# Three down units in halves at the end of each FFN branch, two square buffers, and output scaling behind the root

## The diff under test

At the end of each FFN branch three down units instead of two run in halves: for a = 0 in the order 5, 7, 6, and for a = 1 in the order 6, 7, 5. The split weights of unit 5 lie in columns of the h buffer that are dead by then, so that unit 7 takes the ring slot that unit 3 leaves and is split by GpSimd, not by ScalarE and VectorE; unit 6 is split last. The squares of halves alternate between the two halves of sqb, and wait for the addition two back instead of one. For a = 1 the output scaling moves behind the root of the sum; on the token-mixing borders five of its eight tiles are scaled between the squares of x. The weight part that ScalarE copies for unit n + 1 on those borders is moved to other steps, and the sums over x (`sum_even`) come at earlier steps of TensorE's products.

```diff
 SPLIT = list(range(MOD_U, U_ALL))
+ORDER = list(SPLIT)
+for _s in (0, 2):
+    _n = U_FFN[_s] + 2 * GRP_U - MOD_U
+    ORDER[_n - 2:_n] = [SPLIT[_n - 1], SPLIT[_n - 2]]
 MOD_T = 3 * KT
...
         NEXT = lambda g: (MOD_U, U_C, U_FFN[2])[(g + 1) % 3]
-        UP = lambda g, u: PARTS * (7 * (g // 3) + (0, 1, 4)[g % 3] + u)
+        UP = lambda g, u: PARTS * (5 * (g // 3) + (0, 1, 3)[g % 3] + u)
...
             return (first_loaded if first(l, n) else signals[l].loaded)[slot(l, n)]
+
+        third = h2[:, :, 0:6, HALF:HALF + 2 * P]
         def split_ap(l, n, words):
...
                                 .then_inc(sig.split_done, 1)
+
+                    def split_third(n):
+
+                        pool.wait_ge(arrival(l, n), use(n))
+                        pool.wait_ge(sig.unit_done, UD(DOWNS(0 if n < U_C else 2) - 1))
+                        src = slot_ap(l, n, GF_T * P)
+                        rows = ((0, 2, 2 * P), (2, 4, 2 * P), (4, 5, 2 * P), (5, 6, P))
+                        for a, b, w in rows:
+                            part = src[:, 2 * P * a:2 * P * a + (b - a) * w].rearrange("p (r c) -> p r c", c=w)
+                            nc.gpsimd.tensor_scalar(third[:, 0, a:b, 0:w], part, 1.0, 1.0, ALU.mult, ALU.mult)\
+                                .then_inc(sig.pool_hi, 1)
+                        for q, (a, b, w) in enumerate(rows):
+                            part = src[:, 2 * P * a:2 * P * a + (b - a) * w].rearrange("p (r c) -> p r c", c=w)
+                            pool.wait_ge(sig.pool_hi, ORDER.index(n) * PARTS + q + 1)
+                            nc.gpsimd.tensor_tensor(third[:, 1, a:b, 0:w], part, third[:, 0, a:b, 0:w].bitcast(FP),
+                                                    ALU.subtract).then_inc(sig.split_done, 1)
                     def elsewhere():
...
                                 split(n + u, GF_T * P)
-                            with pool.Fori(0, KT // 2 - 1 - grp) as i:
-                                for u in range(2):
-                                    split(n + 2 + u, GF_T * P, i)
-                            if grp:
-                                split(n + KT - 2, GF_T * P)
-                                elsewhere()
+                            if grp == 0:
+                                with pool.Fori(0, KT // 2 - 1) as i:
+                                    for u in range(2):
+                                        split(n + 2 + u, GF_T * P, i)
+                            else:
+                                for u in range(2, 5):
+                                    split(n + u, GF_T * P)
+                                split_third(n + 5)
+                                split(n + 7, GF_T * P, early=n + 3)
+                                split(n + 6, GF_T * P)
                         if s == 0:
...
                                 up_part(base[1], w[1], b, 0, k)
-                                if b * KT + k in (7, 9, 11, 13):
+                                if b * KT + k in (5, 7, 8, 10):
                                     for e in range(2):
-                                        sum_even(g, 1, b * KT + k - 7 + e)
+                                        sum_even(g, 1, 2 * (5, 7, 8, 10).index(b * KT + k) + e)
                         for k in range(KT):
...
                     def exit(g):
-                        n = DOWNS(g) + KT - 2
-                        base = [claim(n), half(n + 1)]
-                        w = [split_ap(l, n + u, GF_T * P).rearrange("p s (f c) -> p s f c", f=GF_T) for u in range(2)]
+                        n = DOWNS(g)
+                        w = {u: split_ap(l, n + u, GF_T * P).rearrange("p s (f c) -> p s f c", f=GF_T) for u in (6, 7)}
                         def part(u, a, k):
-                            c = base[u] + a * BANK
-                            return three_pass(ps[:, c:c + HALF], (w[u][:, 0, k, :], w[u][:, 1, k, :]),
+                            c = (half(n + u) if u < 7 else 6 * BANK) + a * BANK
+                            ws = [w[u][:, v, k, :] if u > 5 else third[:, v, k // 2, k % 2 * P:(k % 2 + 1) * P]
+                                  for v in range(2)]
+                            return three_pass(ps[:, c:c + HALF], ws,
                                               [a2[:, p, k, COLS[a]] for p in range(2)], k == 0, k == GF_T - 1)
-                        for u in range(2):
-                            if u:
-                                claim(n + 1)
+                        for u in HALVES[0]:
+                            pe.wait_ge(sig.split_done, SD(l, n + u))
+                            pe.wait_ge(sig.unit_evac, EV(n + (3 if u != 6 else 4)))
                             for k in range(GF_T):
                                 last = part(u, 0, k)
                             last.then_inc(half_done, 1)
                         for k in range(GF_T):
-                            last = part(0, 1, k)
+                            last = part(6, 1, k)
                             if k == 4:
                                 sum_odd(g, 0)
                         last.then_inc(sig.unit_done, 1)
                         for k in range(GF_T):
-                            last = part(1, 1, k)
+                            last = part(7, 1, k)
                             if k == GF_T - 1:
                                 last.then_inc(sig.unit_done, 1)
-                            if g < LAST and k in (2, 4, 6, 8):
+                            if g < LAST and k in (2, 5, 8, 10):
                                 for e in range(2):
-                                    sum_even(g, 0, k - 2 + e)
+                                    sum_even(g, 0, 2 * (2, 5, 8, 10).index(k) + e)
+                        for k in range(GF_T):
+                            last = part(5, 1, k)
+                        last.then_inc(sig.unit_done, 1)
                         if g == LAST:
...
-                        act.wait_ge(acc_add, SQ(g, k, a or 0) - 1)
-                        fn(sqb[:, cols], yT[:, k, cols], ACT.Square).then_inc(sq_ready, 1)
+                            act.wait_ge(sig.unit_evac, EV(DOWNS(g) + (k if a is None else 5 + HALVES[1].index(k))))
+                        level = SQ(g, k, a or 0)
+                        act.wait_ge(acc_add, level - (1 if a is None or (k, a) == (0 if g % 3 == 1 else 5, 0) else 2))
+                        fn(sqb[:, cols if a is None else COLS[level % 2]], yT[:, k, cols], ACT.Square).then_inc(sq_ready, 1)
                     def scale(g, k, a):
...
                         else:
-                            for k in range(KT - 3):
+                            for k in range(5):
                                 square(g, k, None)
                                 scale(g, k, None)
-                            for q in range(PARTS):
-                                weight_upper(l, DOWNS(g) + KT - 1, GF_T * P, q)
-                            square(g, 5, None)
-                            scale(g, 5, None)
                             ln_exp()
-                            for k in (6, 7):
+                            square(g, 5, 0)
+                            scale(g, 5, 0)
+                            for k in (7, 6):
                                 square(g, k, 0)
                         root_half(g, 0, 0)
-                        for k in (6, 7):
+                        for k in ((6, 7) if g % 3 == 1 else (7, 6)):
                             scale(g, k, 0)
                         if g == LAST:
-                            for k in (6, 7):
+                            for k in HALVES[1]:
                                 square(g, k, 1)
...
                                 weight_upper(ln, n, SLOT_W, k - 2)
+                            elif g % 3 == 1 and k in (4, 6):
+                                weight_upper(ln, n + 1, SLOT_W, k // 2 - 2)
                         root_half(g, 0, 1)
                         for k in range(KT):
                             upper(HR(g, 0, k), s, k, 0)
                             if g % 3 == 1:
                                 square(g, k, 1)
-                                scale(g, k, 1)
-                            elif k in (1, 3):
-                                square(g, 6 + k // 2, 1)
-                                scale(g, 6 + k // 2, 1)
-                            if 3 <= k < 7:
-                                weight_upper(ln, n + 1, SLOT_W, k - 3)
+                                if k in (1, 3):
+                                    weight_upper(ln, n + 1, SLOT_W, 2 + k // 2)
+                            else:
+                                if k in (1, 3, 5):
+                                    square(g, HALVES[1][k // 2], 1)
+                                if 3 <= k < 7:
+                                    weight_upper(ln, n + 1, SLOT_W, k - 3)
                         root_half(g, 1, 0)
+                        late = range(KT) if g % 3 == 1 else HALVES[1]
+                        for k in late[0:3]:
```

(100 more changed lines are left out.)

3 lines of the change are left out of this document (removed).

## The computation

```python
def rmsnorm(x, w):
    xf = x.astype(jnp.float32)
    y = xf * lax.rsqrt(jnp.mean(xf * xf, axis=-1, keepdims=True) + EPS)
    return (y * w.astype(jnp.float32)).astype(x.dtype)

def modulate(h, shift, scale):
    return h * (1 + scale[:, None]) + shift[:, None]

def swiglu(h, w1, w3, w2):
    return (jax.nn.silu(h @ w1) * (h @ w3)) @ w2

def half_ffn(x, j, s):
    h = modulate(rmsnorm(x, g[2 * s]), mod[:, 3 * s], mod[:, 3 * s + 1])
    y = swiglu(h, p['ffn_w1'][l, j], p['ffn_w3'][l, j], p['ffn_w2'][l, j])
    return x + 0.5 * mod[:, 3 * s + 2][:, None] * rmsnorm(y, g[2 * s + 1])

def layer(x, p, l, mod, ctx):
    x = half_ffn(x, 0, 0)
    h = modulate(rmsnorm(x, g[2]), mod[:, 3], mod[:, 4])
    y, new = token_mixing(h, p, l, ctx)
    x = x + mod[:, 5][:, None] * rmsnorm(y, g[3])
    x = half_ffn(x, 1, 2)
    return x, new
```

## The kernel as it stood

| what | value |
|---|---|
| median of 3 runs | 3068.55 us (3067.97 to 3069.54) |
| profiled execution's own time | 3073.15 us |
| its span | 3071.4 us |
| granted TensorE clock, mean | 0.968 |
| PE busy | 2869.0 us, 93% |
| DVE, POOL, ACT busy | 48%, 47%, 20% |
| chain that ended last: PE, DVE, ACT, POOL | 84%, 6%, 3%, 2% |
| first FFN border: evictions of the first halves of units 6 and 7 begin at | 519.88 and 524.73 us |
| TensorE waiting for h from VectorE, whole span | 48.8 us in 28 waits, the longest 3.8 us |
| TensorE waiting for GpSimd's split weights, whole span | 18.5 us in 10 waits |

### Its profile

The page is one execution under the profiler, slowest core; times in us unless marked ns, Lnnn a source line. Parts: engine busy times, 40 slices in busy tenths (PEclk is TensorE's granted clock), DMA queues, the critical chain, the costliest instruction groups (busy, mean ns, idle before and its releaser), DMA issues.

```text
span 3071.4 us, 49021 instructions
## 1 busy us (share of the span) xinstructions
PE 2869.0 (93%) x19812; PEld 2767.1 (90%) x19812; DVE 1472.5 (48%) x2270; ACT 619.2 (20%) x1163; POOL 1441.4 (47%) x1460
## 2 busy tenths in 40 slices
PE   6999999898888799999989999999988897999997
PEld 3999999888888689999979999989888786999997
DVE  4673663634646577311177627555455556110113
ACT  2010012323214521000241000142232245100012
POOL 2677664333232256655526766614332230656553
PEclk9999999999899899999999999999998897999999
DMA  7333342211002034222224334322110210212211
GB/s 278 124 143 129 128 146 95 97 61 45 32 32 107 30 125 154 98 82 73 71 83 155 134 115 144 118 86 108 46 47 30 90 49 28 82 61 83 79 62 65
DMA packets 57823, 285.43 MB, mean 93 GB/s; under 512 B 6160, under 2 KB 14224, under 8 KB 39376
## 3 DMA queue, kind: packets, MB, share of 16 engines
q1 hardware_dynamic: 50464, 262.84, 24.4%
q10 hardware_dynamic: 7216, 20.60, 1.8%
HBM read 273.45 MB, written 9.97 MB: 92 GB/s over the span
## 4 chain that ended last, share of the span: by engine, by line
PE 84%; DVE 6%; ACT 3%; issue 3%; POOL 2%; DMA 1%; DVEq 1%; ACTq 0%; SPq 0%; POOLq 0%
PE ps L597 25%; PE ps L598 25%; PE ps L599 24%; ACT arena L1126 2%; PE ps L912 2%; PE ps L642 1%; POOL wsplit L543 1%; PE ps L875 1%; PE ps L855 1%; PE ps L895 1%; DMA first_raw<-in_w_mod 1%; DVE arena L1620 1%; PE ps L919 1%; PE ps L890 1%; DVE h L1627 1%
## 5 line engine op out<-in xcount | busy, mean ns | idle before, releaser
L597 PE MATMUL ps<-h,wsplit 128*128 128x320 f32 (+1 forms) x3488 | 1111.8, 319 | 72.6 <-DVE h L1627 48.8
L538 POOL TENSOR_SCALAR wsplit<-raw 128x512 fp32r<-128x512 f32 (+2 forms) x728 | 429.0, 616 | 1589.3 <-PE ps L599 769.4
L598 PE MATMUL ps<-h,wsplit 128*128 128x320 f32 (+1 forms) x3488 | 1092.9, 313 | 0.0
L599 PE MATMUL ps<-h,wsplit 128*128 128x320 f32 (+1 forms) x3488 | 1092.6, 313 | 0.0
L543 POOL TENSOR_TENSOR wsplit<-raw,wsplit 128x512 fp32r<-128x512 f32 (+2 forms) x728 | 1018.6, 1429 | 0.0
L597 PEld LDWEIGHTS ps<-h,wsplit 128*128 128x128 f32 (+1 forms) x3488 | 667.9, 191 | 95.2 <-DVE h L1627 33.5
L598 PEld LDWEIGHTS ps<-h,wsplit 128*128 128x128 f32 (+1 forms) x3488 | 668.7, 192 | 1.7
L599 PEld LDWEIGHTS ps<-h,wsplit 128*128 128x128 f32 (+1 forms) x3488 | 667.8, 191 | 0.0
L597 PE MATMUL ps<-hidden,wsplit 128*128 128x320 f32 x1408 | 439.2, 312 | 2.0 <-POOL wsplit L543 2.0
L599 PE MATMUL ps<-hidden,wsplit 128*128 128x320 f32 x1408 | 435.1, 309 | 0.0
L598 PE MATMUL ps<-hidden,wsplit 128*128 128x320 f32 x1408 | 435.1, 309 | 0.0
(11 more groups left out here) (182 smaller groups left out, 2633.7 us busy)
## 6 DMA issues: line engine op xcount, KB each, us to landing
raw<-in_w SPq DMA_DIRECT2D x88, 1024.0 KB, 5.1
raw<-in_w SPq DMA_DIRECT2D x64, 704.0 KB, 4.2
arena<-in_w_cols SPq DMA_DIRECT2D x60, 512.0 KB, 3.5
tile_b<-in_w_cols SPq DMA_DIRECT2D x60, 512.0 KB, 3.5
raw<-in_w_in SPq DMA_DIRECT2D x30, 1024.0 KB, 4.8
first_raw<-in_w_mod SPq DMA_DIRECT2D x12, 1024.0 KB, 4.9
raw<-in_w_out SPq DMA_DIRECT2D x8, 768.0 KB, 4.2
spill<-xT ACTq DMA_DIRECT2D x2, 2560.0 KB, 8.1
```

The costliest lines, as they stand in the source:

```text
L538: nc.gpsimd.tensor_scalar(w[:, 0, at], src[:, at], 1.0, 1.0, ALU.mult, ALU.mult)\
L597: mm(out, w[0], x[0], start=first, stop=False)
L598: mm(out, w[0], x[1], start=False, stop=False)
L599: return mm(out, w[1], x[0], start=False, stop=last)
```

## Forecast, written ahead of the run

TensorE sets the time, waiting for h that VectorE and ScalarE make in turns; only its idle time can go. Gains of 16, 12 to 13 and 1.5 us, summed as 30 to 31, give 3038 us, between 3023 and 3053.

## Measured

New time over old: 0.9861, so faster.

The changed kernel takes 3026.82 us (median of 4 runs, 3024.29 to 3027.58) against 3069.05 us (4 runs, 3067.97 to 3069.77) for the kernel before: ratio 0.9861, 95% interval [0.9844, 0.9878], 42.2 us faster. Some 2.3 us of the 48.9 lie ahead of the first border. They are there by 100 us, where the first weights arrive, and other runs of both kernels vary by as much at that point.

What follows compares the result with a forecast made beforehand.

Steps and rivals of the forecast that it cites:

- the new pace: Token-mixing borders: with two square buffers and no scaling, VectorE bounds one tile's turn, 1.7 to 2 us instead of 3.48.
- the token-mixing term: Two token-mixing borders: some 6 of 8 tiles of h gain 1.5 us; about 8 us per border, 16 us.
- the late scaling: Token-mixing borders: the scaling taken out of the loop comes back behind the root and takes 1 to 2 us.
- The clock: Token-mixing borders: TensorE at clock 0.50, busy 12.77 of 20 us, needs about as much as VectorE's 1.7 to 2 us.
- The FFN exits: Three FFN borders: half a unit more, 4.8 us, covers the first norm; about 4 us each, 12 to 13 us.
- the last h of the first half: FFN borders: it binds TensorE once the 3.34 us wait goes, and moves up by about 4 us.
- the cost that the prediction had named: FFN borders, later wait of 2.35 us: three scalings stand ahead of ScalarE's evictions, against sums that come earlier.
- The later wait for h: FFN borders: the wait of 2.35 us stays about as it is.
- The end: End of the last branch: the first half's norm is done early, gaining 1.5 us.
- The way to no gain: Four FFN exits: GpSimd splits three units, late by up to 8 us each; 3070 us; within 0.2% 0.04, slower 0.03.

## Afterwards

### Why the prediction was right in direction and range, and too small by a quarter

The prediction put 30 to 31 us on the change and 3038 us on the kernel, with a range of 3023 to 3053; the kernel takes 3026.8, 42.2 us less than before. (Its terms, 16, 12 to 13 and 1.5 us, add up to 29.5 to 30.5.)

**The main cause.** On the two token-mixing borders the first half of h came at one tile in up to 3.48 us (one such step is called a turn here), since VectorE added the squares of tile k - 3 behind a pass that waited for ScalarE's tile k - 2, while ScalarE could not square tile k - 2 before that addition. So pass, addition, square, scaling, weight part and next tile ran one after another. In the changed kernel the addition stands one tile earlier, two buffers take the squares and the scaling is out, and a turn takes 1.59 us, all of it VectorE's own work. The change of these borders alone, with the FFN exits as before, took 3036.7 us, 33 us less than the kernel before, in four runs that lie 14 us apart; in the trace the two stretches fell from 183.1 and 185.6 us to 167.4 and 167.7.

**Moving the addition is enough to open the ring.** The prediction put the new pace down to two square buffers and to the scaling being out, and did not name the addition. Moving the addition one tile earlier in the kernel before, with one buffer and with the scaling in the loop, gave 16.5 us (3053.3), and 20.6 us in the two stretches. In the changed kernel, going back to one buffer gave 3030.7 us, 3.9 more, with turns still 1.58 us; putting the scaling back into the loop gave 3028.5, 1.7 more, within the spread of the runs. With one buffer and the addition put back one tile, the time rose to 3045.0 and the turns to 2.3 and 2.8 us. Each edit opens a link of the same ring, so their gains don't add up. The second buffer alone, with the addition left where it was, was not run: by the waits in the code it should open the same link, so the prediction's reason may hold too, and the runs do not decide it. How the 13 us between the moved addition alone and the whole token-mixing part divide over the buffers, the scaling and the moved weight parts was not measured edit by edit.

**The step that failed: the size of the token-mixing term.** It said that 6 of 8 tiles gain 1.5 us each, since a turn (one tile of h) becomes 1.7 to 2 us and TensorE at clock 0.50 needs about as much, and that the late scaling takes 1 to 2 us: 8 us per border. Measured were 15.8 and 18.3: ahead of the first tile of h 1.7 and 3.2, from the first to the last tile 11.3 and 11.3, and behind it 2.8 and 3.7 us (each stretch cut at the starts of VectorE's passes for these two tiles, before less after). Three parts of the term were short:
- From the first to the last tile of h it took 21.0 us on the first of these borders (1052.48 to 1073.50) and then 9.8 (1044.56 to 1054.31), 11.3 us less, where the prediction had 9. The last two turns, in which VectorE has no new tile to begin, went from 3.48 to 0.99 us. The turns ahead of them take 1.59 (the first 1.42): two of VectorE's passes and an addition start 0.59, 0.40 and 0.60 us apart, so their sum of 1.59 could have been read from the trace of before, where the durations overlap.
- The clock was taken as given. It was 0.50 because TensorE stood, 7.2 of 20 us; with h at the new pace the first 10 us of the ring ran at 0.83 and what followed at 1.00, and with spare matmuls in the waits of the kernel before a window that had 0.50 showed 1.00. In that last run the part behind the last tile of h was 1.7 and 2.5 us shorter than before, so more than half of the 2.8 and 3.7 us there can be the clock's. The Trainium skill, "TensorE: Matmul & The Clock Gate", section "Loop structure matters more than you think", says that the loop nest decides whether matmuls stay at the high clock; the run with spare matmuls in the waits agrees, with 1.00 in the window that had 0.50.
- Behind the loop only a cost of 1 to 2 us for the late scaling was counted. That cost is not refuted: with the scaling put back into the loop the part behind the last tile of h was 1.2 us shorter, but the loop took 2.5 us longer. The gain there, and the first half's squares, were left out of the sum. TensorE waited 1.6 and 2.0 us for those squares before and not at all after.

**The clock was not the main cause.** With spare matmuls in the waits of the kernel before, the clock in the middle of the ring was 1.00 and the turn still 3.49 us; the kernel took 3068.2 us, no different from 3069.7. Only the products behind the ring were 1.5 and 2.5 us faster.

**The FFN exits came near the forecast, in part by another way.** The prediction gave 4 us to each of three, 12 to 13 in all, since half a unit more covers the first norm and the last h of the first half binds TensorE then. Measured were 3.2, 4.5 and 3.1 us, 10.8 in all. On the first of them TensorE's first wait went from 3.34 to 0.30 us, as forecast, and short waits of 0.44 and 0.45 for later tiles remain. Counted from the last whole eviction ahead of the exit, the last h of the first half came 4.6 us earlier, but TensorE did not wait for it. It waited for ScalarE's eviction behind it, 3.50 us instead of 1.57, the cost that the prediction had named (three scalings stand ahead of it), and went on from there 2.5 us earlier. The later wait for h was to stay and went from 2.35 to 1.65 us. The last 1.4 of the 3.2 us came behind that wait, where the same products ran at clock 1.00 instead of 0.90. So the size of this term is partly luck.

**The end** was to give 1.5 us and gave 0.6: the first half's norm is done early, but the last unit's square and addition still lie behind the last product, and the final sum waits 2.2 us instead of 2.8.

**The way to no gain did not occur.** GpSimd, which now splits the third unit as well, was to come late by up to 8 us at each exit. TensorE waited for it 18.4 us in all, and 18.5 in the kernel before.

### What to carry to other kernels

Where two engines hand tiles to and fro in fixed order, write down one turn with the start of each instruction and look for an instruction that stands behind a wait it does not need; moving it one tile earlier can open the ring without a second buffer (2.16 us a turn instead of 3.48 here, with one buffer). Read the new pace as the starts of the slower engine's own instructions, not as a sum of durations. And treat a low TensorE clock in a starved stretch as a result of the starving: it goes when the feed is faster, and raising it by itself gave no measurable time here while the feed stayed slow (3068.2 against 3069.7 us).

### What the runs showed of the hardware that was not expected

TensorE's clock followed the feed inside one border: 0.50 where it had stood 3.8 us for the first tile of h and then 0.8 to 1.5 us for each later one, 1.00 in the middle of the same ring with spare matmuls in those later waits, and 0.83 and then 1.00 when h came every 1.59 us, behind the same first wait of 3.8 us. Two matmuls of 128x320 in a row in the kernel before:

```profile
1071.46 0.47 PE L599 MATMUL ps<-h,wsplit 128*128 128x320 f32 x1
1071.73 0.47 PE L597 MATMUL ps<-h,wsplit 128*128 128x320 f32 x1
```

```profile
520.42 0.31 PE L599 MATMUL ps<-hidden,wsplit 128*128 128x320 f32 x1
520.57 0.31 PE L597 MATMUL ps<-hidden,wsplit 128*128 128x320 f32 x1
```

The first pair lies in the stretch at 0.50 (1.2 GHz), the second in one at 1.00 (2.4 GHz): starts 0.27 and 0.15 us apart. The Trainium skill, "TensorE: Matmul & The Clock Gate", section "Back-to-back issue gap", gives, for a single matmul by itself, the columns divided by 1.2 GHz at the low clock, by which I estimate 0.267 us for 320 columns, and the trace agrees. At the high clock it gives the columns divided by 2.4 GHz and 2.5 ns, an estimate of 0.136 us; the trace shows 0.15, and the measurement decides.
